# Dealing out the dense products between the steps of an attention: 3, 3, 2, 2, 2, 2, 1, 1 in place of two each

### Which function is being tuned?

```python
for l in range(DEPTH):                                   # 2 layers
    h = rms_norm(x, norm_g[l])
    q, k_c, v_c, k_s, v_s, k_w, v_w, g_lin, z_nsa, ... = split(h @ w_in[l])
    y_nsa = nsa_attention(q, ...)      # gates * (compressed + selected + windowed attention), 8 heads of 64
    y_lru = rg_lru(...)
    y_conv = conformer_conv(...)
    mixed = concat([y_nsa * silu(z_nsa), y_lru * silu(z_lru), y_conv * silu(z_conv)])   # 3 x 512 features
    x = x + mixed @ w_out[l]                                                            # 1536 x 1024
```

### Which lines change?

The 16 tiles that fall to each tile of queries are dealt out 3, 3, 2, 2, 2, 2, 1, 1 over its eight steps in place of 2 each. A half of a unit is then complete in steps 1, 2, 4 and 7 of the eight, in place of 1, 3, 5 and 7; VectorE adds the four halves after steps 2, 3, 5 and 8 (the next tile's first), in place of 2, 4, 6 and 8. ScalarE splits the weights after steps 3 and 8 in place of 4 and 8.

```diff
--- before.py
+++ after.py
@@ -2012,6 +2012,16 @@
         S.last.then_inc(S.unit_done[j], 1)
 
 
+NSA_FILL = (3, 3, 2, 2, 2, 2, 1, 1)
+HALF_ADDED = {2: 0, 3: 1, 5: 2, 8: 3}
+
+
+def nsa_fill(n):
+    t, r = divmod(n, 2 * QB)
+    first = t * sum(NSA_FILL) + sum(NSA_FILL[:r])
+    return range(first, first + NSA_FILL[r])
+
+
 def out_add(S, dve, L, i, j, o):
 
     if o == 0:
@@ -2191,7 +2201,7 @@
             return []
 
         pairs_pe(S, pe, S.nsa, L * 64, L * 32, nsa_pairs(S), ident,
-                 lambda n, x: [out_fill(S, pe, L, n // 16, n % 16 * 2 + y) for y in range(2)] if x == 0 else None, nsa_ready)()
+                 lambda n, x: [out_fill(S, pe, L, *divmod(y, 4 * KT)) for y in nsa_fill(n)] if x == 0 else None, nsa_ready)()
 
         pe.wait_ge(S.first_added, L * 8 + 9)
         for j in range(4):
@@ -2359,8 +2369,8 @@
             nc.scalar.activation(S.qh[t][:, P:SEQ], seq(S.q, t)[:, P:SEQ], ACT.Copy).then_inc(S.nsa_hi, 1)
 
         def nsa_after(n):
-            if n and n % 4 == 0:
-                i, j = divmod(n // 4 - 1, 4)
+            if n % 8 == 3 or (n and n % 8 == 0):
+                i, j = divmod(2 * (n // 8) - (n % 8 == 0), 4)
                 used(L, B_OUTL + j, i)
             if n > 8 and n % 8 == 3:
                 mix_hi(n // 8 - 1)
@@ -2663,9 +2673,10 @@
                                     ALU.subtract).then_inc(S.nsa_lo, 1)
 
         def nsa_after(n):
-            if n and n % 2 == 0:
-                i, r = divmod(n // 2 - 1, 8)
-                out_add(S, dve, L, i, *divmod(r, 2))
+            r = n % 8 if n % 8 or n == 0 else 8
+            if r in HALF_ADDED:
+                i, h = divmod((n - r) // 8 * 4 + HALF_ADDED[r], 8)
+                out_add(S, dve, L, i, *divmod(h, 2))
             if n in (6, 7):
                 key_lo(("ks", "kw")[n - 6])
             if n in (8, 14, 22):
```

### What did one profiled run look like?

One profiled execution on the slowest core, in us unless ns is written; L12 is line 12 of the kernel. 1 busy time (PEld: TensorE's weight loads), 2 busy tenths in 40 slices (PEclk: granted clock), 3 DMA queues, 4 the chain that ended last, 5 costly groups with the idle time before them and its releaser, 6 DMA issues.

```text
span 2581.7 us, 35308 instructions
## 1 busy us (share of the span) xinstructions
PE 2530.7 (98%) x12592; PEld 1980.0 (77%) x12592; DVE 1559.9 (60%) x2562; ACT 1141.3 (44%) x1980; POOL 1056.4 (41%) x440
## 2 busy tenths in 40 slices
PE   8999999999999999999999999999999999999998
PEld 6867667788888788676677888886887777887776
DVE  6248748743223462576487334226899866899765
ACT  3344444533223343444535233225437665347654
POOL 4432223354445444321243544443447612447612
PEclk9999999999999999999999999999999999999999
DMA  6321112233332243221132332332234211334211
GB/s 200 101 87 62 50 50 82 82 98 98 97 97 97 90 117 94 74 67 49 42 98 89 107 98 90 97 98 77 87 98 151 90 42 50 98 100 150 89 34 58
DMA packets 66896, 228.00 MB, mean 88 GB/s; under 512 B 8784, under 2 KB 8912, under 8 KB 66768
## 3 DMA queue, kind: packets, MB, share of 16 engines
q1 hardware_dynamic: 66192, 224.73, 27.6%
q10 hardware_dynamic: 576, 1.57, 0.2%
HBM read 216.57 MB, written 2.10 MB: 85 GB/s over the span
## 4 chain that ended last, share of the span: by engine, by line
PE 91%; DVE 4%; ACT 3%; issue 1%; POOL 1%; DVEq 0%; ACTq 0%; DMA 0%; SPq 0%
PE bank L412 25%; PE bank L414 24%; PE bank L413 24%; PE bank L635 3%; PE bank L605 3%; PE bank L621 2%; PE bank L611 1%; PE bank L918 1%; PE bank L1308 1%; POOL w_lo L508 1%; ACT work L673 1%; PE bank L892 1%; DVE work L716 1%; PE bank L1280 1%; PE bank L1279 1%
## 5 line engine op out<-in xcount | busy, mean ns | idle before, releaser
L508 POOL TENSOR_TENSOR w_lo<-w_raw,w_hi 128x1024 fp32r<-128x1024 f32 x404 | 1012.1, 2513 | 1516.0 <-ACT w_hi L421 1509.2
L412 PE MATMUL bank<-x_hi,w_hi 128*128 128x512 f32 x1984 | 798.8, 403 | 22.1 <-DVE x_lo L2735 10.4
L414 PE MATMUL bank<-x_hi,w_lo 128*128 128x512 f32 x1984 | 775.6, 391 | 0.0
L413 PE MATMUL bank<-x_lo,w_hi 128*128 128x512 f32 x1984 | 774.3, 390 | 0.0
L421 ACT ACTIVATE w_hi<-w_raw 128x1024 fp32r<-128x1024 f32 x400 | 419.1, 1055 | 437.7 <-PE bank L414 356.7
L412 PEld LDWEIGHTS bank<-x_hi,w_hi 128*128 128x128 f32 x1984 | 373.7, 188 | 116.1 <-issue 22.8
L414 PEld LDWEIGHTS bank<-x_hi,w_lo 128*128 128x128 f32 x1984 | 373.2, 188 | 80.2
L413 PEld LDWEIGHTS bank<-x_lo,w_hi 128*128 128x128 f32 x1984 | 374.3, 189 | 71.2 <-issue 1.0
L412 PE MATMUL bank<-rhs_hi,w_hi 128*128 128x512 f32 x624 | 244.4, 392 | 0.0
L413 PE MATMUL bank<-rhs_lo,w_hi 128*128 128x512 f32 x624 | 242.9, 389 | 0.0
L414 PE MATMUL bank<-rhs_hi,w_lo 128*128 128x512 f32 x624 | 242.7, 389 | 0.0
(11 more groups left out here) (456 smaller groups left out, 3375.2 us busy)
## 6 DMA issues: line engine op xcount, KB each, us to landing
w_raw<-w SPq DMA_DIRECT2D x404, 512.0 KB, 3.5
work<-proj SPq DMA_DIRECT2D x60, 64.0 KB, 2.1
ln_in<-x SPq DMA_DIRECT2D x4, 512.0 KB, 7.5
out<-residual SPq DMA_DIRECT2D x8, 256.0 KB, 2.1
p_raw<-p ACTq DMA_DIRECT2D x2, 512.0 KB, 3.5
silu_z_nsa<-b_q SPq DMA_DIRECT2D x16, 64.0 KB, 2.4
work<-b_q SPq DMA_DIRECT2D x16, 64.0 KB, 2.8
silu_z_nsa<-b_kc SPq DMA_DIRECT2D x8, 64.0 KB, 2.0
```

The lines of the kernel that those rows point to most:

```text
L412: nc.tensor.matmul(out, wh, xh, start=first, stop=False)
L413: nc.tensor.matmul(out, wh, xl, start=False, stop=False)
L414: S.last = nc.tensor.matmul(out, wl, xh, start=False, stop=last)
L508: S.nc.gpsimd.tensor_tensor(S.wl[s][:, :], S.raw[s][:, :], S.wh[s][:, :].bitcast(F32), ALU.subtract).then_inc(S.lo_ready[s], 1)
```

### How fast was the old version?

| what | value |
|---|---|
| time, median of 3 runs | 2585.16 us |
| profiled execution: own time / span | 2583.53 / 2581.7 us |
| mean granted TensorE clock | 0.997 |
| busy: TensorE matmul, weight load | 2530.7 us (98%), 1980.0 us (77%) |
| busy: VectorE, ScalarE, GpSimd | 1559.9 us (60%), 1141.3 us (44%), 1056.4 us (41%) |
| chain that ended last: TensorE's share | 91% |
| 2043 to 2155 us (attention, first layer of the second kind): busy TensorE, VectorE, ScalarE | 110.03, 75.25, 70.24 of 112.00 us |
| 2426 to 2546 us (the same, second layer): busy TensorE, VectorE, ScalarE | 118.03, 78.31, 74.92 of 120.00 us |

### What was predicted before the run?

TensorE was taken to bound the attention touched. A gain of 1.2 us against a loss of 0.8 us gave about -0.4 us, no measurable change: 2584.8 us, range 2582.0 to 2588.0; within 0.2%: 0.89.

### Faster or slower?

About level: a run takes 0.21% more time than it did.

The changed kernel takes 2590.47 us (median of 14 runs, 2589.25 to 2592.55); the kernel before, run beside it, 2584.86 us (14 runs, 2583.75 to 2586.34). The ratio is 1.0021, 95% interval 1.0014 to 1.0029: 5.6 us slower.

The account below looks back on a forecast made before the run.

Parts of the forecast that it names:

- the price put on what moves around the tiles: Additions on VectorE and splits on ScalarE, moved by a step: 0.1 us on each of 8 tiles of queries, +0.8 us.
- The bound: Attention of the second kind of layer: TensorE bounds the time, waiting only 1.9 us in 112 in the first layer.
- The wait for the query's low part: TensorE's wait on VectorE falls behind two steps that gain a tile each; its 0.6 us goes in both layers: -1.2 us.
- The slack of the steps left with one tile: Scores come 0.7 us earlier, leaving 0.2 of 0.9 us slack; transposes at about 2101.5, probabilities scaled at 2101.49: just enough.
- The way to slower that it named: Slacks don't hold, each of 8 tiles of queries loses 0.7 us: about 5.6 us, 2590.8 us; slower by over 0.2%: 0.07.
- The addition that moved ahead of a row maximum: With a split ahead of the exponentials, it may cost 0.6 us in the first tile of queries.

### Why was the prediction wrong?

The prediction was 2584.8 us, at most 2588.0; measured were 2590.47. Steps that became too short are not the main cause of the 5.6 us. Two things now fall together that did not before. GpSimd makes the low part of a unit of weights a step sooner and holds up VectorE: 2.7 us of the two layers' attention in the traces. And TensorE needs a bank of sums a step sooner than before, just when VectorE empties it: 1.8 us. With ScalarE's split put back, the first half added a step earlier and the tiles still dealt 3, 3, 2, 2, 2, 2, 1, 1, the kernel took 2584.61 us beside 2584.81 before.

**The step that failed** is the price put on what moves around the tiles. The prediction saw that additions and splits "move by a step" and put 0.1 us on each of the 8 tiles of queries, 0.8 us in all, with 0.6 us as the worst in a first tile of queries. In the trace the steps that lose time lose about 3 us in each layer, 6 us in all. Two things were missed.

- *GpSimd behind ScalarE's split.* The prediction asked what the earlier split does to ScalarE's exponentials and not what it sets off: GpSimd's low part of the same weights, 2.37 us, now follows without a gap on its low parts of the activations. VectorE's product of row sums and gates, two elements wide, came up just then and took 2.10 us in place of 0.37. Behind it the transposes and the scores of two steps were late, about 1.25 us in each of two layers (0.90 and 0.35). With the split alone put back the kernel took 2586.69 us, 3.8 us less than the changed one, of which its trace shows 2.7 in the two attentions; with the split left early and GpSimd alone held back the kernel took 2588.10 us beside 2585.41 before, and the trace gave the same 2.7 us.
- *The bank of the third half.* Each tile of queries fills four halves, in two banks that take turns. Three tiles in the first two steps let the third half start in step 3 (of eight, counted from 0) in place of 4, in the bank whose sum VectorE adds after step 2. That addition is one that the change did not move; before, there was a step between. Step 3 became 0.35 us longer by it in three of four tiles of queries, and 0.18 in the first. With that one addition placed a step earlier the kernel took 2588.16 us, 2.3 us less than the changed one, of which its trace shows 1.8. The prediction weighed the additions only as load on VectorE, not as the release of a bank, and had no term for this wait.

**The bound was right.** TensorE sets the pace, 64 tiles stay 64, and with the two causes taken out no time is won or lost. There was little to win: TensorE waited for 2 of 120 us in such a stretch before the change.

**The gain was right in kind.** The wait for the query's low part was to go, 0.6 us in each layer. It shrank by 0.4 us with the change, and went once the held product was out of the way.

**The slack of the steps left with one tile was right but for the last.** The prediction found 0.2 us left for the scores and next to nothing for the transposes, and that this just holds. In the second and third tile of queries these steps became shorter by 0.69 to 0.70 us, the whole price of a tile (the prediction read 0.73 from two tiles). Behind a layer's last scores the two steps gave back 1.21 us for two tiles, 0.17 too little: with one tile ahead of them the transposes come only 0.15 us after VectorE's scaling and seem to wait for it.

**The way to slower that it named came out near by chance.** It gave 2590.8 us if each of the 8 tiles of queries lost 0.7 us in such steps; 2590.47 us were measured. But these steps lost 0.35 us in the first tile of queries, and only behind the held product, and 0.17 at the end of a layer. The addition that moved ahead of a row maximum cost what was feared in the first tile of queries, 0.60 us with the additions and splits moved but two tiles in each step, and 0.42 with the change, where the step before had already lost 0.18.

One thing stays open: the traces give 5.1 us to the two attentions and the medians 5.6, and for the split put back 2.7 against 3.8; with both causes taken out it is 4.7 against 5.9. In the profiled executions all such differences lie ahead of the first attention, where these kernels do the same work. Why one reaches that point later than another, by up to 1.6 us, no run shows.

### What carries over to other kernels?

When filler work on a full engine is dealt out anew, the filler is the cheap part. Follow what its completion triggers on the other engines: which bank it needs next and who empties that bank how long before, and which instruction on a third engine starts as soon as a split is done. Where a buffer's next use moved to just behind its release, it cost 0.35 us each time; leave a full step between the two. Place a long GpSimd instruction where VectorE's short ones on the critical chain don't meet it.

### What did the runs show of the hardware?

A GpSimd subtraction of 128 x 1024 elements held a VectorE product of 128 x 2 until it ended: 2.10 us in place of the 0.16 that the product takes with the split put back, ended 0.01 us apart. Such a subtraction did not slow VectorE's row maxima over two banks (1.29 us beside GpSimd's instruction with the split put back, and 1.29 later, at 2070.25, with GpSimd idle). GpSimd's low parts of the activations held VectorE's two scalings of 128 x 384, which have one tensor as input: 2.72 us in place of 0.75, and each ended 0.22 us behind one of GpSimd's instructions. They did not slow the addition of a bank to the residual (0.68 us at 2063.35, as at 2072.36 with GpSimd idle):

```profile
2063.35 0.68 DVE L2032 TENSOR_TENSOR residual<-residual,bank 128x512 f32<-128x512 f32 x1
```

The Trainium skill, page "SBUF — State Buffer", section "Who interferes with whom", says that a VectorE instruction with two inputs in SBUF contends with a GpSimd instruction that reads SBUF, and that whichever issues first holds the shared ports for the whole instruction; one with at most one input in SBUF, outside the modes that take both ports, does not contend. This trace agrees: the product has both inputs in SBUF and waited out the 2.37 us instruction that had started 0.28 us earlier, and the addition, with one input in a bank, took its usual 0.68 us. Whether the scalings run in a mode that takes both ports no run shows.

A wait shows smaller than its cost: at the hand-over of the bank the trace has 0.15 us of idle time, and the first dense matmul stands 0.35 us later behind the mask's than with the addition a step earlier. Behind a layer's last scores it shows no wait at all, and from tile to transposes it is 0.94 us, about 0.14 more than the 1.49 of two tiles less one tile.
